# Hybrid four-mixer attention block: one engine empties the turned scores, differential values in feature pairs

## The chip, the core and the metric

One core of a Trainium2 chip runs the whole program. The metric is the device time of one execution in microseconds. Engines are named as in the profile: PE is TensorE (PEld its weight loads), DVE is VectorE, ACT is ScalarE, POOL is GpSimd, SP is SyncE.

## The reference, cut to what matters

Two layers. In each, normalised tokens (256 context and 512 latent, 1024 features) are projected into four groups of attention heads, whose outputs are concatenated and projected back; then comes a mixture of 16 experts. The four groups: A (4 heads, 64 wide, windowed, with a sink), B (4 heads, 96 wide), C (differential: 8 score heads of 32 in 4 pairs, values 64 wide), D (4 heads, 64 wide). Latent tokens read context and latent keys, context tokens only context keys; the second layer has no context queries. What the change is about:

```python
p = jax.nn.softmax(s, axis=-1)
o = jnp.einsum('bhgqk,bkhd->bqhgd', p.astype(v.dtype), v)
...
def diff_combine(o, lam_params, subln, layer):
    o = o.reshape(b, s_len, C_HEADS, 2, C_V)
    out = o[:, :, :, 0] - lam.astype(o.dtype) * o[:, :, :, 1]
    return merge_heads(rmsnorm(out, subln) * (1 - lam_init))
```

The group C is normalised per token and head after the two softmaxes are subtracted, so its outputs are needed with the token on the partition once.

## The kernel before, in words

Everything is f32. A layer is: input projections; attention over query tiles of 128 tokens (6 tiles in layer 0, of which the first two are context tiles with 256 keys; 4 in layer 1); a router; the experts, whose weights are loaded by SP through a ring of 1 MB slots. SP starts that ring for a layer when TensorE raises `open` (line 1084, after the scores of all tiles are issued).

Attention is one software pipeline, written out by `attention_plan` (line 126). A tile has 16 units, u0 to u15: A is u0 to u3, B u4 to u7, C u8 to u11 (two score slots each, one for each half of the difference), D u12 to u15. Step s = 16 i + u does four things on TensorE, in this order (lines 1023 to 1086): the scores of unit s into one of two PSUM tensors `psS` (two banks each); the turning of unit s-2 (`v`), up to six 128x128 transposes of its exponentials into `psT` (banks 4 and 5, 768 columns); the product with the values of unit s-3 (`pv`) into `psO` (bank 6); then small turns (line 791: "Q" turns parts of the next tile's queries, "T" the normalised output of C of the tile before) into the free end of bank 5, and two of the 16 pieces of the output projection of the tile before into bank 7 (line 826; steps 3 to 6 and 8 to 11, from `O_COUNT`). Which steps have small turns is set by `T_AT` and `Q_AT` (lines 57 to 59): T at u0; A, B0, B1, D, C1 at u5, u6, u7, u12, u13.

VectorE's queue in a step (lines 1891 to 1970): masks (A only), row maximum and negative bias `nb` of unit s (L1904 to L1914); its share of emptying `psT`, the columns from 512 on (L1923), or a bare increment of the semaphore `PTd` where there are none (L1925); reciprocals of row sums, or for C the mixing of the two exponentials (L1934 to L1943); the scaling of a finished group of four units (L1944 to L1959); the beginning and the end of C's normalisation (`norm_begin`, `norm_end`, lines 1874 to 1888; the power in between is on POOL). ScalarE's queue in a step (lines 1466 to 1503): the first 512 columns of `psT` (line 1474, semaphore `PTa`), the exponentials of unit s with their sums (L1489, recorded as L1266), every fourth step the copy of half of bank 6 (line 1499), then the small turns out of bank 5 (line 1301).

The waits that matter: the turning of unit v needs the exponentials of v, `PTa` and `PTd` of v-1, and the emptying of the last small turn (lines 1032 to 1046). Scores need the exponentials of the unit before last; those of C units and of u12 need the exponentials just before them (line 1009). A small turn needs `PTd` of the unit turned in its step (line 803). The values of units go three buffers round (`PT`, line 307).

Values of A, B and D: two units at a time, at odd u, as products with the value columns as the 64 stationary columns, one unit on each half of the array's columns; the result lies by feature. The reciprocals of their row sums are brought into the same layout by products with a broadcast `rr` (line 1070), four at a time at u = 2, 6 and 14. Values of C: one unit at a time, with the turned exponentials as the 128 stationary columns (line 1058); the result lies by token, and half of its columns are not used. VectorE scales it from bank 6 (L1952, L1953) into `OS` and normalises it there, and "T" turns it to lie by feature for the output projection.

Of the kernel before, what the change touches and what calls it, by code (L numbers as in the profile page):

```python
# [10 lines left out]
ALU = mybir.AluOpType  # L11
# [45 lines left out]
T_AT = 0  # L57
Q_PARTS = ("A", "B0", "B1", "D", "C1")
Q_AT = {5: "A", 6: "B0", 7: "B1", 12: "D", 13: "C1"}
# [90 lines left out]
def norm_steps(plan):  # L150

    return {n: entry[2] // TURNS for n, entry in enumerate(plan) if entry[2] is not None and entry[2] % TURNS == 11}
# [76 lines left out]
def backbone_program(nc, A, out):  # L229
    ctx = ExitStack()  # L230
    with ctx:
# [171 lines left out]
        once = {n: sem(n) for n in "open want gd gt gtev rbp rb fg fgev yh yl wb wo lgev pe_ex prb at dup dupT ffn_done xready fxn_sq fxn xr lp st xt xtd lgp lgpc xp done silu prod hp Cn bn qs S T oj oe nb PTa PTd rr Oc he y win0 win1 mixed Og xg cp".split()}  # L403
# [26 lines left out]
        def shared_groups(l, i, g):  # L430

            return 3 * (l * TT + i) + (0, 1, None, 2)[g] + 1
# [267 lines left out]
        def _(pe):  # L700
# [60 lines left out]
            for l in range(L):  # L761
# [29 lines left out]
                def turn(kind, i, name, values=None):  # L791
# [7 lines left out]
                    else:  # L799
                        b, col = 5, 256  # L800
                        pe.wait_ge(z["me"], n - 1)
                        if values is not None:
                            pe.wait_ge(z["PTd"], l * TT * TURNS + values + 1)
# [219 lines left out]
                for step, (s, v, pv, turns, pieces, ahead) in enumerate(PLANS[l]):  # L1023
# [7 lines left out]
                    if v is not None:  # L1031
# [7 lines left out]
                        if v:  # L1039
                            pe.wait_ge(z["PTa"], l * TT * TURNS + v)  # L1040
                            pe.wait_ge(z["PTd"], l * TT * TURNS + v)
# [9 lines left out]
                    if pv is not None:  # L1051
                        i, u = divmod(pv, TURNS)
                        pe.wait_ge(z["PTa"], l * TT * TURNS + pv + 1)
                        pe.wait_ge(z["PTd"], l * TT * TURNS + pv + 1)
                        kt = [k for k, _ in places_of(tiles[i], LAST_SLOT[u])]
                        if pv >= 4 and (u % 4 == 0 if 8 <= u < 12 else u % 4 == 1):
                            pe.wait_ge(z["Og"], 4 * (l * TT + i) + u // 4)
                        if 8 <= u < 12:
                            for n, k in enumerate(kt):
                                a, b = PT[pv % 3] + n * P, VV + k * 768 + VCOL[u]  # L1060
                                last = mm(psO[:, u % 4 * P:(u % 4 + 1) * P], ar[:, a:a + P], ar[:, b:b + P], n == 0, n == len(kt) - 1)
                            last.then_inc(z["O"], 1)
                        elif u % 2:
                            for n, k in enumerate(kt):
                                for h in range(2):
                                    a, b = PT[(pv - 1 + h) % 3] + n * P, VV + k * 768 + VCOL[u] + 64 * h
                                    last = mm(psO[64 * h:64 * h + 64, u % 4 // 2 * P:(u % 4 // 2 + 1) * P], ar[:, b:b + 64],
                                              ar[:, a:a + P], n == 0, n == len(kt) - 1)
                            last.then_inc(z["O"], 2)
                        if u % 4 == 2 and u // 4 != 2:  # L1070
                            pe.wait_ge(z["rr"], shared_groups(l, i, u // 4))
                            for n in range(4):
                                r0 = i % 2 * SLOTS + LAST_SLOT[u - 2] + n
                                mm(psO[n % 2 * 64:n % 2 * 64 + 64, (2 + n // 2) * P:(3 + n // 2) * P],
                                          view(rr, 0, P, r0, (0, 64)), ident[:, :])
                    for x in turns:
                        turn(*x, values=v)
                    for x in pieces:
                        output_piece(*x)
# [184 lines left out]
        def _(act):  # L1264
# [31 lines left out]
            for l in range(L):  # L1296
# [169 lines left out]
                for step, (s, v, pv, turns, pieces, ahead) in enumerate(PLANS[l]):  # L1466
                    if v is not None:
# [4 lines left out]
                        w = min(len(keys_of(tiles[i], LAST_SLOT[u])), 4) * P  # L1472
# [22 lines left out]
                    if pv is not None and pv % 4 == 3 and pv % TURNS // 4 != 2:  # L1495
# [88 lines left out]
        def _(dve):  # L1584
# [108 lines left out]
            for l in range(L):  # L1693
# [197 lines left out]
                for step, (s, v, pv, turns, pieces, ahead) in enumerate(PLANS[l]):  # L1891
# [328 lines left out]
```

## Time and profile before

| | us |
|---|---|
| median of three runs (lowest, highest) | 2220.06 (2217.28, 2224.57) |
| the profiled execution: time | 2215.74 |
| the profiled execution: span, first to last instruction | 2213.9 |
| attention, layer 0 (first scores to end of last turnings) | 273.6 to 617.3 |
| attention, layer 1 | 1431.8 to 1683.6 |

The mean granted TensorE clock is 0.974 of full speed. One f32 product or turning stands in the trace as one or two records; a pair of 12 products has 24 records, a single C unit's 6 products have 12. The time in a row is from the start of the first record to the end of the last; TensorE's next group often starts a little before that end. Weight loads (PEld) lie beside the products.

### The profile page before, as it was taken

The numbers are of one execution on the slowest core, as the hardware profiler recorded it, in microseconds if no ns is written. First come the engines' busy times: TensorE is split into PE (matmuls) and PEld (weight loads), VectorE is DVE, ScalarE is ACT, GpSimd is POOL, SyncE is SP. The second block draws the span as 40 slices with busy tenths as digits, with TensorE's granted clock in tenths as the row PEclk, the third lists the DMA queues.
The fourth block names the chain that finished last, engine by engine and source line by source line (L and its number), as shares of the span: only waits on it lengthen the run. The fifth ranks groups of instructions, "written<-read, shape, count | busy, mean of one in ns | idle before, by whom it ended". The sixth has DMA issues, their size and how long they took to land. (4 is left out here: it accounts for less than half of the span.)

```text
span 2213.9 us, 27681 instructions
## 1 busy us (share of the span) xinstructions
PE 2000.4 (90%) x10862; PEld 955.0 (43%) x10862; DVE 713.4 (32%) x1825; ACT 512.4 (23%) x1212; POOL 157.1 (7%) x155
## 2 busy tenths in 40 slices
PE   5999988999988999999999899889998698888875
PEld 3445454555543332323323556456555233333322
DVE  3322345666552100101001632366655202020203
ACT  3211144554441010100100421254444100000001
POOL 1101100000001001020100201000000000000000
PEclk9999979999999999999999999999999899999999
DMA  9832110000078999999999302100005999999995
GB/s 343 305 136 75 24 53 1 1 2 1 1 287 364 422 374 408 400 373 426 364 410 423 144 20 76 41 37 1 1 1 218 370 427 426 427 427 426 427 426 230
DMA packets 90938, 515.69 MB, mean 233 GB/s; under 512 B 10594, under 2 KB 15628, under 8 KB 36540
## 3 DMA queue, kind: packets, MB, share of 16 engines
q1 hardware_dynamic: 84496, 493.29, 54.9%
q0 software_dynamic: 4416, 15.21, 2.3%
q10 hardware_dynamic: 1900, 5.43, 0.6%
q8 instruction: 89, 1.46, 0.3%
q14 instruction: 37, 0.30, 0.0%
HBM read 498.69 MB, written 15.20 MB: 232 GB/s over the span
## 5 line engine op out<-in xcount | busy, mean ns | idle before, releaser
L702 PE MATMUL psS<-arena 128*64 128x512 f32 (+9 forms) x4552 | 1139.1, 557 | 66.4 <-DMA arena<-in_w_up 24.1
L702 PEld LDWEIGHTS psS<-arena 128*64 128x64 f32 (+4 forms) x4552 | 452.5, 159 | 663.1 <-issue 591.7
L705 PE MATMUL psT<-ident,arena 128*128 128x128 f32 (+1 forms) x1036 | 170.4, 287 | 79.1 <-DVE arena L1923 21.0
L1909 DVE TENSOR_REDUCE mx<-psS 128x1 f32<-128x768 f32 (+2 forms) x200 | 165.4, 827 | 160.3 <-PE psS L702 157.1
L1266 ACT ACTIVATE arena<-psT 128x512 f32<-128x512 f32 (+5 forms) x265 | 130.2, 493 | 304.8 <-PE psT L705 291.9
L2092 DVE TENSOR_TENSOR arena<-arena,psS 128x512 f32<-128x512 f32 x32 | 20.6, 684 | 549.4 <-PE psS L702 549.4
L1266 ACT ACTIVATE arena<-psS 128x128 f32<-128x128 f32 (+5 forms) x158 | 61.8, 421 | 571.7 <-PE psS L702 526.3
L705 PEld LDWEIGHTS psT<-ident,arena 128*128 128x128 f32 (+1 forms) x1036 | 117.5, 143 | 171.7 <-issue 110.1
L702 PE MATMUL psT<-arena 128*32 128x512 f32 x1536 | 174.5, 595 | 0.0
L1266 ACT ACTIVATE arena<-psS,nb 128x768 f32<-128x768 f32 (+2 forms) x200 | 158.6, 794 | 14.6 <-DVE nb L1914 13.0
L702 PE MATMUL psO<-arena 128*64 128x128 f32 (+2 forms) x1600 | 149.4, 293 | 0.0
L702 PE MATMUL psM<-arena 128*128 128x512 f32 x288 | 139.5, 610 | 0.6 <-issue 0.6
L627 POOL TENSOR_TENSOR pw<-pw 128x8 f32<-128x8 f32 x46 | 75.5, 1640 | 885.0 <-DVEq L1599 885.0
L702 PEld LDWEIGHTS psO<-arena 128*64 128x64 f32 (+1 forms) x1600 | 122.6, 158 | 18.7 <-issue 18.5
L1266 ACT ACTIVATE arena<-psO,modcol,eff 128x128 f32<-128x128 f32 (+1 forms) x63 | 28.3, 505 | 363.6 <-PE psO L705 363.6
L2106 DVE SCALAR_TENSOR_TENSOR arena<-psS,LG,arena 128x512 f32<-128x512 f32 x32 | 22.5, 746 | 235.9 <-PE psS L702 231.8
L702 PEld LDWEIGHTS psT<-arena 128*32 128x32 f32 x1536 | 45.1, 109 | 115.9 <-issue 114.4
L702 PEld LDWEIGHTS psM<-arena 128*128 128x128 f32 x288 | 49.9, 192 | 45.9 <-issue 45.8
L1266 ACT ACTIVATE output_high<-arena 128x512 fp32r<-128x512 f32 x22 | 12.6, 621 | 192.4 <-DVE arena L2106 192.4
L702 PE MATMUL psS<-arena,scm 128*32 128x512 f32 x320 | 43.4, 637 | 10.4 <-DMA arena<-in_w_mod 5.6
L702 PE MATMUL psS<-X,arena 128*64 128x512 f32 x96 | 43.5, 596 | 3.8 <-DMA tables<-in_w_up 3.0
L639 POOL COPY arena<-arena 64x256 f32<-64x256 f32 x30 | 12.7, 423 | 483.2 <-ACT arena L1266 483.1
(228 smaller groups left out, 1330.9 us busy)
## 6 DMA issues: line engine op xcount, KB each, us to landing
arena<-in_w_gate SPq DMA_DIRECT2D x117, 1024.0 KB, 17.4
arena<-in_w_up SPq DMA_DIRECT2D x116, 1024.0 KB, 18.8
arena<-in_w_down SPq DMA_DIRECT2D x116, 1024.0 KB, 25.9
arena<-in_w_mod SPq DMA_DIRECT2D x48, 1024.0 KB, 7.5
arena<-in_w_in SPq DMA_DIRECT2D x6, 2048.0 KB, 7.8
arena<-in_w_out SPq DMA_DIRECT2D x8, 512.0 KB, 7.8
arena<-in_w_out SPq DMA_DIRECT2D x2, 2048.0 KB, 15.9
normed_rows<-arena ACTq DMA_DIRECT2D x8, 512.0 KB, 8.1
```

The costliest lines, as they stand in the source:

```text
L627: nc.gpsimd.tensor_tensor(pw[:, 8:16], pw[:, 0:8], pw[:, 16:24], ALU.pow).then_inc(s_pout, 1)
L639: nc.gpsimd.tensor_copy(ar[64:128, a + 256:a + 512], ar[0:64, a:a + 256]).then_inc(z["qs"], 1)
L702: return nc.tensor.matmul(o, lhsT, rhs, start=start, stop=stop)
L705: return nc.tensor.transpose(o, in_, ident[0:n, 0:n])
L1266: return nc.scalar.activation(o, i, f, **kw)
L1909: link(V.reduce_max(mx[:, par:par + 1], view(S, 0, P, 0, (512, 2), (1, n)), axis=AX.XY))
L2092: last = V.tensor_tensor(ar[:, a:a + 512], ar[:, a:a + 512], bank(2 * g + h), ALU.mult)
L2106: last = V.scalar_tensor_tensor(ar[:, a:a + 512], bank(2 * g + h), LG[:, c:c + 1], gate((2 if g == 2 else 0) + h), ALU.mult, ALU.mult)
```

## The change

- ScalarE empties all columns of `psT`; VectorE's copy, its increment and the semaphore `PTd` are gone, and everything that waited for `PTd` waits for `PTa`.
- C's values are computed like those of the other groups: at u9 and u11, two units on the two column halves, by feature into the lower half of bank 6. ScalarE copies them out (the copy at the end of a group is now made for C too), TensorE transposes them back by token at the step whose `pv` is u12 (semaphore `Cf`), VectorE scales them from the upper half of bank 6, and the normalisation begins one step later (`norm_steps`).
- The reciprocals are taken in pairs of units instead of fours, and their broadcast products stand right behind the pair's values.
- "T" moves from u0 to u2, the turns A, B0 and B1 one step earlier (u4, u5, u6); in a step the pieces of the output projection now stand ahead of the small turns.

```diff
-T_AT = 0
+T_AT = 2
-Q_AT = {5: "A", 6: "B0", 7: "B1", 12: "D", 13: "C1"}
+Q_AT = {4: "A", 5: "B0", 6: "B1", 12: "D", 13: "C1"}
...
-    return {n: entry[2] // TURNS for n, entry in enumerate(plan) if entry[2] is not None and entry[2] % TURNS == 11}
+    return {n: entry[2] // TURNS for n, entry in enumerate(plan) if entry[2] is not None and entry[2] % TURNS == 12}
...
-            return 3 * (l * TT + i) + (0, 1, None, 2)[g] + 1
+            return 4 * (l * TT + i) + g + 1
+        def shared_pairs(l, i, u):
+            return 6 * (l * TT + i) + (u if u < 8 else u - 4) // 2 + 1
...
-                            pe.wait_ge(z["PTd"], l * TT * TURNS + values + 1)
+                            pe.wait_ge(z["PTa"], l * TT * TURNS + values + 1)
...
-                        if pv >= 4 and (u % 4 == 0 if 8 <= u < 12 else u % 4 == 1):
-                            pe.wait_ge(z["Og"], 4 * (l * TT + i) + u // 4)
-                        if 8 <= u < 12:
-                            for n, k in enumerate(kt):
-                                a, b = PT[pv % 3] + n * P, VV + k * 768 + VCOL[u]
-                                last = mm(psO[:, u % 4 * P:(u % 4 + 1) * P], ar[:, a:a + P], ar[:, b:b + P], n == 0, n == len(kt) - 1)
-                            last.then_inc(z["O"], 1)
-                        elif u % 2:
+                        if pv >= 4 and u % 4 == 1:
+                            pe.wait_ge(z["Og"], shared_groups(l, i, u // 4) - 1)
+                        if u % 2:
                             for n, k in enumerate(kt):
                                 for h in range(2):
                                     a, b = PT[(pv - 1 + h) % 3] + n * P, VV + k * 768 + VCOL[u] + 64 * h
                                     last = mm(psO[64 * h:64 * h + 64, u % 4 // 2 * P:(u % 4 // 2 + 1) * P], ar[:, b:b + 64],
                                               ar[:, a:a + P], n == 0, n == len(kt) - 1)
+                            if not 8 <= u < 12:
+                                pe.wait_ge(z["rr"], shared_pairs(l, i, u))
+                                for h in range(2):
+                                    r0 = i % 2 * SLOTS + LAST_SLOT[u] - 1 + h
+                                    last = mm(psO[64 * h:64 * h + 64, (2 + u % 4 // 2) * P:(3 + u % 4 // 2) * P],
+                                              view(rr, 0, P, r0, (0, 64)), ident[:, :])
                             last.then_inc(z["O"], 2)
-                        if u % 4 == 2 and u // 4 != 2:
-                            pe.wait_ge(z["rr"], shared_groups(l, i, u // 4))
-                            for n in range(4):
-                                r0 = i % 2 * SLOTS + LAST_SLOT[u - 2] + n
-                                mm(psO[n % 2 * 64:n % 2 * 64 + 64, (2 + n // 2) * P:(3 + n // 2) * P],
-                                          view(rr, 0, P, r0, (0, 64)), ident[:, :])
+                        elif u == 12:
+                            pe.wait_ge(z["Oc"], shared_groups(l, i, 2))
+                            for c in range(2):
+                                a = QN + tiles[i] * QNW + (4 + c) * P
+                                last = tr(psO[:, (2 + c) * P:(3 + c) * P], ar[:, a:a + P])
+                            last.then_inc(z["Cf"], 1)
+                    for x in pieces:
+                        output_piece(*x)
                     for x in turns:
                         turn(*x, values=v)
-                    for x in pieces:
-                        output_piece(*x)
...
-                        w = min(len(keys_of(tiles[i], LAST_SLOT[u])), 4) * P
+                        w = len(keys_of(tiles[i], LAST_SLOT[u])) * P
                         a = PT[v % 3]
                         a_(ar[:, a:a + w], psT[:, 0:w]).then_inc(z["PTa"], 1)
...
-                    if pv is not None and pv % 4 == 3 and pv % TURNS // 4 != 2:
+                    if pv is not None and pv % 4 == 3:
...
-                    if v is not None:
-                        i, u = divmod(v, TURNS)
-                        dve.wait_ge(z["T"], l * TT * TURNS + v + 1)
-                        if v >= 3:
-                            dve.wait_ge(z["O"], v - 2)
-                        w = len(keys_of(tiles[i], LAST_SLOT[u])) * P
-                        a = PT[v % 3]
-                        if w > 512:
-                            V.tensor_copy(ar[:, a + 512:a + w], psT[:, 512:w]).then_inc(z["PTd"], 1)
-                        else:
-                            dve.sem_inc(z["PTd"], 1)
...
-                        elif u % 4 == 3:
+                        elif u % 2:
                             dve.wait_ge(z["P"], s1 + 1)
                             if u < 4:
-                                link(V.tensor_tensor(rs[:, p1 - 3:p1 + 1], rs[:, p1 - 3:p1 + 1], esk[:, i % 2 * 4:i % 2 * 4 + 4], ALU.add))
-                            V.reciprocal(rr[:, p1 - 3:p1 + 1], rs[:, p1 - 3:p1 + 1]).then_inc(z["rr"], 1)
+                                e = i % 2 * 4 + u - 1
+                                link(V.tensor_tensor(rs[:, p1 - 1:p1 + 1], rs[:, p1 - 1:p1 + 1], esk[:, e:e + 2], ALU.add))
+                            V.reciprocal(rr[:, p1 - 1:p1 + 1], rs[:, p1 - 1:p1 + 1]).then_inc(z["rr"], 1)
...
+                    elif pv is not None and pv % TURNS == 12:
+                        i = pv // TURNS
                         p0 = i % 2 * SLOTS
...
+                        link(V.reciprocal(view(rr, 0, P, p0 + 8, (2, 4)), view(rs, 0, P, p0 + 8, (2, 4))))
+                        dve.wait_ge(z["Cf"], l * TT + i + 1)
+                        if i:
+                            dve.wait_ge(z["me"], turns_through(PLANS[l], ("T", i - 1, None)))
+                        V.tensor_tensor(ar[:, OS:OS + 256], bank(6, col=256, w=256), view(rr, 0, P, p0 + 8, (2, 4), (0, 64)),
+                                        ALU.mult).then_inc(z["Og"], 1)
```

## Rows read from the trace of the kernel before

**Rows 1.** The page, part 1: busy time, share of the span, instructions.

```profile
PE 2000.4 (90%) x10862; PEld 955.0 (43%) x10862; DVE 713.4 (32%) x1825; ACT 512.4 (23%) x1212; POOL 157.1 (7%) x155
```

**Rows 2.** Windows of the two attention stretches; the first row names the columns.

```profile
core 0: us, PE busy (x) PEld busy (x) DVE busy (x) ACT busy (x) POOL busy (x), PEclk, DMA share, GB/s
273.60:617.30 343.70, 310.69 (x2121) 195.06 (x2122) 201.57 (x511) 164.09 (x410) 22.92 (x38) 0.95 0.04 12
1431.80:1683.60 251.80, 228.69 (x1629) 146.12 (x1629) 157.49 (x365) 126.77 (x274) 14.75 (x24) 0.98 0.06 15
```

**Rows 3.** Waits of PE in layer 0's attention: us in total, times, longest us.

```profile
PE psT L705 <- DVE arena L1923: 10.6, 11, 2.0
PE psT L705 <- DVEq L1925: 10.1, 8, 2.7
...
PE psT L705 <- issue: 4.1, 3, 1.6
```

**Rows 4.** Waits of PE in layer 1's attention.

```profile
PE psT L705 <- DVE arena L1923: 10.5, 11, 2.0
...
PE psT L705 <- issue: 4.5, 3, 2.0
```

**Rows 5.** Timeline (start us, us, what): values of a pair, broadcasts, a C unit, pieces.

```profile
1521.08 1.53 PE L702 MATMUL psO<-arena 128*64 128x128 f32 x24
1522.54 1.98 PE L702 MATMUL psM<-arena 128*128 128x512 f32 x4
...
1526.11 0.66 PE L702 MATMUL psO<-ident,rr 128*64 128x128 f32 x8
...
1535.33 1.50 PE L702 MATMUL psO<-arena 128*128 128x128 f32 x12
...
1536.67 1.88 PE L702 MATMUL psM<-arena 128*128 128x512 f32 x4
```

**Rows 6.** Timeline: unit u9, from its scores to the next, and a 256-column emptying.

```profile
1524.45 0.93 PE L702 MATMUL psS<-arena 32*128 32x384 f32 x8
...
1526.22 0.60 ACT L1266 ACTIVATE arena<-psT 128x512 f32<-128x512 f32 x1 [2.60 <-PE psT L705]
...
1527.57 0.42 DVE L1923 COPY arena<-psT 128x256 f32<-128x256 f32 x1
1527.68 0.90 ACT L1266 ACTIVATE arena<-psS,nb 128x768 f32<-128x768 f32 x1
...
1528.72 0.93 PE L702 MATMUL psS<-arena 32*128 32x384 f32 x8
...
1542.01 0.38 ACT L1266 ACTIVATE arena<-psT 128x256 f32<-128x256 f32 x1
```

**Rows 7.** Timeline of PE: scores of u11 and u15, idle times, next tile's u4.

```profile
1533.76 0.93 PE L702 MATMUL psS<-arena 32*128 32x384 f32 x8
...
1548.20 0.92 PE L702 MATMUL psS<-arena 64*128 64x384 f32 x4
...
1551.95 0.84 PE L705 MATMUL psT<-ident,arena 128*128 128x128 f32 x6 [1.19 <-DVE arena L1923]
...
1556.21 0.41 PE L705 MATMUL psT<-ident,arena 128*128 128x128 f32 x2 [1.96 <-issue]
...
1560.03 0.73 PE L705 MATMUL psT<-ident,arena 128*128 128x128 f32 x5 [0.33 <-DVE arena L1923]
...
1565.35 1.46 PE L702 MATMUL psS<-arena 96*128 96x384 f32 x4
```

**Rows 8.** PE in u7 and u8: a middle tile, a last tile, and its window.

```profile
1518.74 0.40 PE L705 MATMUL psT<-ident,arena 128*96 128x128 f32 x2 [1.06 <-DVE arena L1923]
1519.41 0.93 PE L702 MATMUL psS<-arena 32*128 32x384 f32 x8 [0.28 <-ACT arena L1266]
...
580.84 0.93 PE L702 MATMUL psS<-arena 32*128 32x384 f32 x8 [1.73 <-ACT arena L1266]
...
582.61 2.83 PE L702 MATMUL psO<-arena 128*64 128x128 f32 x24
...
582.00:584.00 2.00, 2.00 (x20) 1.72 (x20) 1.93 (x5) 1.28 (x3) 0.00 (x0) 0.58 0.00 0
```

More of the change, by code:

```diff
@@ L401, in backbone_program @@
                      "P O mj me gp ge ce") for l in range(L)]
-        once = {n: sem(n) for n in "open want gd gt gtev rbp rb fg fgev yh yl wb wo lgev pe_ex prb at dup dupT ffn_done xready fxn_sq fxn xr lp st xt xtd lgp lgpc xp done silu prod hp Cn bn qs S T oj oe nb PTa PTd rr Oc he y win0 win1 mixed Og xg cp".split()}
+        once = {n: sem(n) for n in "open want gd gt gtev rbp rb fg fgev yh yl wb wo lgev pe_ex prb at dup dupT ffn_done xready fxn_sq fxn xr lp st xt xtd lgp lgpc xp done silu prod hp Cn bn qs S T oj oe nb PTa rr Oc Cf he y win0 win1 mixed Og xg cp".split()}
         for z in Z:
@@ L1040, in _ @@
                             pe.wait_ge(z["PTa"], l * TT * TURNS + v)
-                            pe.wait_ge(z["PTd"], l * TT * TURNS + v)
                             jobs = [x for p in PLANS[l][:step] for x in p[3]]
@@ L1944, in _ @@
-                    if pv is not None and pv % 4 == 3:
+                                e = i % 2 * 4 + u - 1
+                                link(V.tensor_tensor(rs[:, p1 - 1:p1 + 1], rs[:, p1 - 1:p1 + 1], esk[:, e:e + 2], ALU.add))
+                            V.reciprocal(rr[:, p1 - 1:p1 + 1], rs[:, p1 - 1:p1 + 1]).then_inc(z["rr"], 1)
+                    if pv is not None and pv % 4 == 3 and pv % TURNS != 11:
                         i, u = divmod(pv, TURNS)
-                        g = u // 4
-                        p0 = i % 2 * SLOTS
-                        if g == 2:
-                            dve.wait_ge(z["O"], pv + 1)
-                            if i:
-                                dve.wait_ge(z["me"], turns_through(PLANS[l], ("T", i - 1, None)))
-                            link(V.reciprocal(view(rr, 0, P, p0 + 8, (2, 4)), view(rs, 0, P, p0 + 8, (2, 4))))
-                            V.tensor_tensor(view(ar, 0, P, OS, (128, 2), (64, 2), (1, 64)),
-                                            bankv(6, 0, P, 0, (256, 2), (192, 2), (1, 64)),
-                                            view(rr, 0, P, p0 + 8, (4, 2), (2, 2), (0, 64)), ALU.mult).then_inc(z["Og"], 1)
-                        else:
-                            o = QN + tiles[i] * QNW + 2 * g * P
-                            dve.wait_ge(z["Oc"], shared_groups(l, i, g))
-                            V.tensor_tensor(ar[:, o:o + 256], ar[:, o:o + 256], bank(6, col=256, w=256), ALU.mult).then_inc(z["Og"], 1)
@@ new lines, in _ @@
+                        o = QN + tiles[i] * QNW + u // 4 * 2 * P
+                        dve.wait_ge(z["Oc"], shared_groups(l, i, u // 4))
+                        V.tensor_tensor(ar[:, o:o + 256], ar[:, o:o + 256], bank(6, col=256, w=256), ALU.mult).then_inc(z["Og"], 1)
+                    elif pv is not None and pv % TURNS == 12:
+                        i = pv // TURNS
+                        p0 = i % 2 * SLOTS
+                        link(V.reciprocal(view(rr, 0, P, p0 + 8, (2, 4)), view(rs, 0, P, p0 + 8, (2, 4))))
[4 more added lines that the diff above has]
+                                        ALU.mult).then_inc(z["Og"], 1)
```

1 line of the change is left out of this document (removed).

## The prediction, made before the changed kernel was run

> **What bounds it now.** I read the page's busy times first [rows 1]: TensorE is busy nine tenths of the span, VectorE and ScalarE a third or less. All that the diff touches lies in the two attention stretches, so I took the view by windows for those [rows 2]: 343.7 us in layer 0 and 251.8 us in layer 1, 596 us together, with a DMA share of 0.04 and 0.06. Nothing is being loaded there: the expert weights wait for the `open` semaphore that TensorE raises when the last scores are issued. So a microsecond won before that point moves everything behind it, and I count it in full.
>
> Inside the stretches TensorE is busy 310.7 and 228.7 us; some 56 us are idle, and the view of waits names their causes [rows 3, 4]. VectorE's copy of the last third of the turned exponentials (L1923), and the bare increment that stands in its place where a unit has at most 512 columns (L1925), cost 10.6 + 10.1 us in layer 0 and 10.5 us in layer 1; the "issue" rows (4.1 and 4.5 us) are the small turn "T", which waits for the same copy. That is 39.8 us. The temptation is to book them all as gain; a wait taken away only uncovers the next one, so I follow one latent tile through its 16 units (u0 to u15) in the timeline.
>
> **Part by part, for a latent tile with 768 keys.**
>
> *Values.* A single C unit's product takes 1.50 us and the next work starts 1.34 us after it; a pair on column halves takes 1.53 us and holds TensorE 1.46 us [rows 5]. Each pair of C units saves 2 x 1.34 - 1.46 = 1.22 us of TensorE, a tile 2.44 us, eight latent tiles 19.5 us. Added: two 128x128 transposes back by token, 0.4 us by the like turn in [rows 7].
>
> *Emptying.* ScalarE takes 0.60 us for 512 columns and 0.38 us for 256 [rows 6], so I take 0.60 + 0.22 = 0.82 us for 768 (lower bound 0.60, upper bound two copies, 0.60 + 0.38 = 0.98). VectorE loses its 0.42 us.
>
> *u8 to u10.* Here a ring bounds: both exponentials of a C unit must be done before the next scores. In u9 the copy starts at 1526.22, the second exponential at 1527.68 lasts 0.90 us, and the next scores start at 1528.72, 4.27 us after the last at 1524.45 [rows 6]. ScalarE works through that ring without a pause, so the longer copy makes it 4.27 + 0.22 = 4.5 us. The reciprocal broadcasts (0.66 us for four products, [rows 5]) go two by two behind the pairs: +0.3 us in u8 and in u10, where TensorE is the bound, and the 0.6 us that u9 loses is not got back, since the ring holds it. Together +0.8 us (bounds +0.2, if the ring hides the broadcasts, and +1.2).
>
> *u11 to u14.* From the scores of u11 (1533.76) to those of u15 (1548.20) it is 14.44 us [rows 7]. The singles' 2.44 us go. But the even units then have no values between one turning and the next. In u13 the small turn "C1" follows the turning at once and waits for the whole 0.82 us copy, about 1.0 us with the hand-over on both sides; and TensorE, earlier, waits, I estimate, some 0.7 us more for VectorE's mixing and for the evacuation of the small turns. Net -0.7 us (bounds -2.4 and 0). The last tile of a layer has no small turns there: -1.6 us; in layer 1's first tile, which waits for the ring anyway, I take -0.2.
>
> *u15 to the next u4.* 1548.20 to 1565.35 is 17.15 us, with 1.19 + 1.96 + 0.33 us of idle time on VectorE's copy [rows 7]. All three go. What is late next: C's normalisation now starts one step later (ScalarE's copy, two transposes, VectorE's product), and behind it on VectorE's queue stand the masks and maxima of u0 and u1; the exponential of u1 thus ends late, ScalarE's copy of u0 is queued behind that exponential, and "T" in u2 waits for the copy: 0.9 us. The turning in u3 then waits 0.6 us for ScalarE to empty "T". With the 0.4 us of transposes: 17.15 - 3.48 + 1.5 + 0.4 = 15.6, that is -1.6 us (bounds -3.1 and +0.3). Four transitions are like this; into the last tile, with fewer keys and less idle time, I take -1.0, twice.
>
> *u4 to u7.* Pieces before turns hide the waits of the query turns, but the 1.06 us before the "B1" turn in u7 [rows 8] bring nothing: the next scores wait there for the exponential of u7, which the longer copy delays by 0.2 us. With one turn more in u4 and 0.4 us of wait less in u5: +0.1 us a tile, +0.9 in layer 1's first.
>
> *Context tiles* (256 keys; copies unchanged). The 10.1 us of L1925 [rows 3] go, and the mask and maximum chain behind the normalisation gives part back: -6 us (bounds 0 and -10.1). *After a layer's last scores* the turning waits 0.82 us for ScalarE instead of up to 2.0 us for VectorE (the longest wait in [rows 3, 4]): -0.7 us, twice.
>
> Sum: u8 to u10 8 x 0.8 = +6.4; u11 to u14 -(5 x 0.7 + 0.2 + 2 x 1.6) = -6.9; u15 to u4 -(4 x 1.6 + 2 x 1.0) = -8.4; u4 to u7 +1.6; context -6; ends -1.4. Together **-14.7 us**.
>
> *The clock.* With "B1" moved to u6, u7 holds one unbroken idle time of about 1.9 us in place of 1.06 + 0.28 us with a turn between. In a layer's last tile, where no query turn stands there, it is 1.73 us, and behind it the granted clock is 0.58, partly at 1.2 GHz, and the pair takes 2.83 us [rows 8] instead of 1.53. With the broadcast also doubled I price that at 1.30 + 0.3 = 1.6 us. It could come in five more tiles: between 0 and +8 us. The 1.96 us before "T" [rows 7] were not followed by a lower clock, so I take half: +4 us.
>
> **Forecast:** -14.7 + 4 = -10.7 us. The profiled execution took 2215.7 us (2213.9 of span and 1.8 around it), 4.3 us under the median of 2220.06. It would become about 2205.0, and the median **2209.4 us**. With the clock's bounds its own range is 2203 to 2216.
>
> **Rivals.**
>
> *All the waits go.* If ScalarE's copy is never late, 39.8 us of waits and 19.5 us of values less 8 x 0.4 of transposes go: -56 us, 2164. For it: the rows 3 and 4 are that large and VectorE is rid of 0.42 us a step. Against it: in u9 the scores already wait for ScalarE, not for VectorE [rows 6]. A halfway case gives 2192. Chance 0.12.
>
> *The clock falls behind u7 in all five tiles:* +8 instead of +4, with up to 0.5 us in the small turns, gives 2213 to 2217. For it: both last tiles did so. Against it: 1.96 us elsewhere did not. Chance 0.20.
>
> *Slower: ScalarE's single copy becomes the hand-over of every step.* The turning of the next unit needs both banks empty; before, 0.60 us on ScalarE and 0.42 us on VectorE ran side by side. If 0.22 us is added in each of 8 x 16 steps, and not in u9 and u7 alone (where it is in the sum), that is 112 x 0.22 = +25 us: -10.7 + 25 = +14, 2234. It decides from about 80 of the 112 steps on, where 0.22 us each make up 10.7 + 6.7 us. For it: even units of C now have only the 0.93 us of scores [rows 6] between two turnings. Against it: in u3 to u11 of a tile pieces of 1.9 us [rows 5] lie over the copy. Chance 0.15. The Trainium skill speaks for this rival: "TensorEngine Tiling (Array Packing)", section "Performance Considerations", PSUM Bottleneck, advises to use both ScalarE and VectorE to empty PSUM. By that rule alone the change is a loss of the 2234 kind; the ring in u9 agrees with the rule, the long idle times behind VectorE's queue speak against it, and no row shows a 768-column copy.
>
> That the pairs do not run side by side can be left out: the pair's 24 records take 1.53 us, the single's 12 take 1.50 [rows 5].
>
> **How the numbers follow.** A measurement of this kernel can tell about 0.3% (6.7 us) from no change: faster is under 2213.4, slower over 2226.7. Forecast 0.53, of which 0.8 lies under 2213.4: 0.42 faster, 0.11 same. All waits go: 0.12 faster. Clock: 0.03 faster, 0.17 same. ScalarE: 0.14 slower, 0.01 same. So faster 0.57, same 0.29, slower 0.14. The range reaches down to the halfway case of the first rival (2192) and up to the point from which the slower one decides (2227); I let it out to 2190 and 2228. Outside lie about 0.06 below and 0.10 above.
>
> **What would show it.** Right: C pairs of 24 records and 1.5 us in two of four C units; a 768-column copy of about 0.82 us and no copy on VectorE; scores of u9 to u10 4.5 us apart; u11 to u15 about 13.7, u15 to u4 about 15.6 us; "T" still idle some 0.9 us, now behind ScalarE; an idle time near 1.9 us ahead of u8. Wrong: if PE's waits in the two stretches fall from about 57 us to under 25, the first rival holds; if turnings wait for ScalarE's copy in most steps, the third; if the context tiles do not shorten by some 6 us, that term falls.

## The result and the profile after

The changed kernel takes 2206.83 us (median of 5 runs, 2205.52 to 2210.39) beside 2219.07 us for the kernel before on the same chip: a ratio of 0.9944, with a 95% interval from 0.9931 to 0.9958, or 12 us less. The forecast was 2209.4 us. Its profiled execution took 2205.5 us, with a span of 2203.7 (before: 2213.9). Of these 10.2 us the two attention stretches, from their first scores to their last, give 6.9 (337.37 to 335.38 and 244.31 to 239.40 us). Another 2.9 lie directly behind the last scores, up to the turn "T" of the last tile (11.08 to 9.65 us in layer 0, 11.09 to 9.65 in layer 1). In work that the change does not touch, the first scores come 1.4 us earlier (they stand anywhere from 271.8 to 274.9 us in the kernels of this study), and the rest is 1.0 us longer.

First the page's busy times, to hold beside [rows 1]. TensorE lost 15.5 us and VectorE 36.0, ScalarE gained 19.8:

```profile
PE 1984.9 (90%) x10882; PEld 936.8 (43%) x10882; DVE 677.4 (31%) x1753; ACT 532.2 (24%) x1222; POOL 156.7 (7%) x155
```

The windows of the two attention stretches, the counterpart of [rows 2]. TensorE is busy 528.4 us in place of 539.4, but the granted clock is lower in both (0.92 for 0.95, 0.97 for 0.98):

```profile
core 0: us, PE busy (x) PEld busy (x) DVE busy (x) ACT busy (x) POOL busy (x), PEclk, DMA share, GB/s
272.10:612.60 340.50, 306.12 (x2134) 188.39 (x2134) 182.25 (x475) 174.38 (x416) 22.04 (x38) 0.92 0.04 12
1426.70:1676.20 249.50, 222.31 (x1680) 139.54 (x1681) 141.16 (x328) 137.75 (x281) 14.51 (x24) 0.97 0.07 22
```

TensorE's waits in layer 0 and then in layer 1 (us in total, times, longest), the counterpart of [rows 3, 4]. The 39.8 us behind VectorE's copy are gone. TensorE's scores waited for ScalarE before as well, in layer 0 and in layer 1:

```profile
PE psS L702 <- ACT arena L1266: 6.5, 10, 1.7
```

```profile
PE psS L702 <- ACT arena L1266: 6.9, 8, 2.0
```

After, the waits behind ScalarE are 50.7 us in place of 14.0 (these two rows and 0.6), so nearly all of what went has come back there:

```profile
PE psS L706 <- ACT arena L1269: 20.5, 17, 1.9
PE psT L709 <- ACT arena L1269: 7.1, 11, 1.0
PE psT L709 <- issue: 4.0, 6, 1.3
PE psT L709 <- DVE arena L1929: 2.0, 8, 0.6
```

```profile
PE psS L706 <- ACT arena L1269: 18.1, 14, 2.8
PE psT L709 <- ACT arena L1269: 5.0, 7, 1.0
PE psT L709 <- issue: 2.8, 5, 0.8
```

The timeline of a middle tile (layer 0, the fourth of its six), the counterpart of [rows 6, 7]. The 768-column copy takes 0.81 us; ScalarE goes from the copy straight to two exponentials (the row shown is the first), and the scores of u9 and u10 stand 4.40 us apart (forecast 4.5, before 4.27). In u13 the small turn "C1" waits 0.99 us (forecast 1.0), in u2 the turn "T" 0.79 us (forecast 0.9):

```profile
454.68 0.93 PE L706 MATMUL psS<-arena 32*128 32x384 f32 x8 [1.87 <-ACT arena L1269]
...
459.94 0.93 PE L706 MATMUL psS<-arena 32*128 32x384 f32 x8
...
461.71 0.81 ACT L1269 ACTIVATE arena<-psT 128x768 f32<-128x768 f32 x1 [2.68 <-PE psT L709]
462.42 0.90 ACT L1269 ACTIVATE arena<-psS,nb 128x768 f32<-128x768 f32 x1
...
464.34 0.93 PE L706 MATMUL psS<-arena 32*128 32x384 f32 x8 [0.95 <-ACT arena L1269]
...
479.85 0.41 PE L709 MATMUL psT<-ident,arena 128*128 128x128 f32 x2 [0.99 <-ACT arena L1269]
...
483.30 0.92 PE L706 MATMUL psS<-arena 64*128 64x384 f32 x4
...
494.59 0.41 PE L709 MATMUL psT<-ident,arena 128*128 128x128 f32 x2 [0.79 <-issue]
...
498.54 1.46 PE L706 MATMUL psS<-arena 96*128 96x384 f32 x4
```

And u8 of the next tile: behind the same 1.9 us of idle time ahead of u8, here the turning takes 1.54 us and the pair 2.41, where the tile above has 0.88 and 1.53. The granted clock is 0.56 from 518.20 to 521.90 us, so for most of that time at its lower level of 1.2 GHz, the counterpart of [rows 8]:

```profile
517.28 0.95 PE L706 MATMUL psS<-arena 32*128 32x384 f32 x8 [1.88 <-ACT arena L1269]
518.16 1.54 PE L709 MATMUL psT<-ident,arena 128*128 128x128 f32 x6
519.63 2.41 PE L706 MATMUL psO<-arena 128*64 128x128 f32 x24
```

Lengths read off TensorE's timelines, from scores to scores, in us (a middle latent tile of layer 0 unless told otherwise):

| stretch | before | after | forecast | measured |
|---|---|---|---|---|
| u8 to u11, clock not fallen | 14.35 | 14.91 | +0.8 | +0.56 |
| u11 to u15 | 14.44 | 13.70 | -0.7 | -0.74 |
| u11 to u15, last tile | 14.23 | 12.45 | -1.6 | -1.78 |
| u15 to the next u4 | 16.87 | 15.24 | -1.6 | -1.63 |
| u15 to u4 of the last tile | 15.12 | 13.69 | -1.0 | -1.43 |
| u4 to u8 | 19.07 | 18.74 | +0.1 | -0.33 |
| first scores to the third tile's u4 (context) | 98.01 | 100.20 | -6 | +2.2 |
| last scores to the last tile's "T" (twice) | 11.08 | 9.65 | -0.7 | -1.43 |
| clock behind u7, middle tiles | none of 5 fallen | 2 of 5 | half of 5, 1.6 each | 16.53, 16.48 (+1.6 each) |

So the latent tiles came out nearly as they were followed, the context tiles did not. Two things were open: what the context tiles were held by, and which parts of the change carry the 12 us.

### The profile page after: what moved, and what is told of

The parts are those of the page before. It is cut to its first block and busy times, and to the rows that moved or that the text cites. A ratio compares the mean times of both kernels' runs of the same rounds, so it can differ in the third digit from the quotient of the medians.

```text
span 2203.7 us, 27261 instructions
## 1 busy us (share of the span) xinstructions
PE 1984.9 (90%) x10882; PEld 936.8 (43%) x10882; DVE 677.4 (31%) x1753; ACT 532.2 (24%) x1222; POOL 156.7 (7%) x155
## 5 line engine op out<-in xcount | busy, mean ns | idle before, releaser
L706 PEld LDWEIGHTS psS<-arena 128*64 128x64 f32 (+4 forms) x4552 | 447.9, 158 | 679.9 <-issue 592.6
L1269 ACT ACTIVATE arena<-psT 128x768 f32<-128x768 f32 (+7 forms) x265 | 152.6, 577 | 283.5 <-PE psT L709 268.9
L706 PE MATMUL psO<-arena 128*64 128x128 f32 (+1 forms) x1600 | 125.3, 297 | 0.0
L706 PEld LDWEIGHTS psO<-arena 128*64 128x64 f32 (+1 forms) x1600 | 96.8, 146 | 22.9 <-issue 22.7
L706 PE MATMUL psS<-tables,arena 128*64 128x512 f32 x96 | 44.1, 603 | 2.9 <-DMA arena<-in_w_down 1.6
```

The lines of the kernel that those rows point to most:

```text
L706: return nc.tensor.matmul(o, lhsT, rhs, start=start, stop=stop)
L1269: return nc.scalar.activation(o, i, f, **kw)
```

## The experiments

Ratios are to the kernel before, timed beside it; an expectation in us is held against the ratio times 2219.

**Two engines again.** VectorE's copy back in the changed kernel.

```diff
+                        if w > 512:
+                            V.tensor_copy(ar[:, a + 512:a + w], psT[:, 512:w]).then_inc(z["PTd"], 1)
+                        else:
+                            dve.sem_inc(z["PTd"], 1)
...
-                        w = len(keys_of(tiles[i], LAST_SLOT[u])) * P
+                        w = min(len(keys_of(tiles[i], LAST_SLOT[u])), 4) * P
```

> The changed kernel, but VectorE again empties the columns from 512 on (with the semaphore for it); pairs for C, turns and broadcasts stay as changed. Theory (the gain of ScalarE alone is that nothing waits for VectorE's queue): the waits behind VectorE come back, above all around the normalisation in u15 to u3, so 8 to 14 us over the changed kernel's 2206.8, that is 2215 to 2221; u9 to u10 goes back from 4.40 to about 4.27 us. Rival (two engines side by side empty faster, 0.60 instead of 0.82 us, and this decides in most steps): 3 to 12 us under it, 2195 to 2204.

Measured: 1.0011 [0.9997, 1.0024], 2221 us; u9 to u10 4.27 us. The theory held, at the upper end of its range: everything else of the change, without ScalarE alone, gains nothing. The timeline in u2 of layer 0's fifth tile shows the price: a turning waits 2.16 us for VectorE's copy (L1928), and the pair behind it takes 2.68 us because the clock has fallen too (granted clock 0.54 from 498.01 to 500.50 us).

```profile
497.34 0.74 PE L709 MATMUL psT<-ident,arena 128*128 128x128 f32 x5 [2.16 <-DVE arena L1928]
498.01 2.68 PE L706 MATMUL psO<-arena 128*64 128x128 f32 x24
```

**ScalarE alone, and nothing else**, in the kernel before.

```diff
-                        w = min(len(keys_of(tiles[i], LAST_SLOT[u])), 4) * P
+                        w = len(keys_of(tiles[i], LAST_SLOT[u])) * P
...
-                            V.tensor_copy(ar[:, a + 512:a + w], psT[:, 512:w]).then_inc(z["PTd"], 1)
```

> The kernel before, but ScalarE empties all columns of the turned exponentials; values of C, reciprocals and turns stay as before. Theory: the 39.8 us of waits behind VectorE's copy go, but most come back behind ScalarE: 4 to 13 us under the 2219 of the kernel before, 2206 to 2215. Rival (the single copy is the hand-over of every step): 2225 to 2234. Rival (all waits go): about 2180.

Measured: 1.0032 [1.0020, 1.0044], 2226 us: slower. My theory fell, and the time lies in the rival's range, but not by the rival's mechanism. A hand-over longer by 0.22 us in every step would show in u4 to u8, and that is 19.10 us there (before 19.07); u11 to u15 even fell to 14.13. What grew is u0 to u4, from 15.2 to 17.9 and 19.0 us. ScalarE's and VectorE's timelines between two tiles show why:

```profile
492.72 0.43 DVE L1884 TENSOR_TENSOR arena<-arena,gC 128x256 f32<-128x256 f32 x1
...
494.02 0.96 DVE L1907 TENSOR_REDUCE mx<-psS 128x1 f32<-128x768 f32 x1
```

```profile
495.46 0.88 ACT L1264 ACTIVATE arena<-psS,nb 128x768 f32<-128x768 f32 x1
...
496.34 0.37 ACT L1264 ACTIVATE arena<-psT 128x256 f32<-128x256 f32 x1
```

```profile
493.35 0.41 PE L705 MATMUL psT<-ident,arena 128*128 128x128 f32 x2 [0.38 <-DVEq L1886]
...
496.86 1.51 PE L705 MATMUL psT<-ident,arena 128*128 128x128 f32 x6 [2.25 <-ACT arena L1264]
...
502.19 2.83 PE L702 MATMUL psO<-arena 128*64 128x128 f32 x24
```

"T" (493.35) stands in u0. ScalarE empties it only at 496.34, behind the exponential of u0, which waits for masks and maximum that stand on VectorE's queue behind the end of C's normalisation (492.72). The next turning waits 2.25 us for that, and then the clock has fallen (granted clock 0.50 from 496.86 to 505 us): the pair takes 2.83 us.

**"T" in u2**, with ScalarE alone and without.

```diff
-T_AT = 0
+T_AT = 2
```

> The kernel before with ScalarE emptying alone (as in the second run of this study) and the small turn T moved from u0 to u2; nothing else. Theory (ScalarE alone pays only if T does not stand at u0, where it waits for the normalisation and holds the turnings of u15 and u0 behind it): u0 to u4 of a middle tile falls from 17.9 to 19.0 us to 13.4 to 14.5, u8 to u11 stays at 14.5; 15 to 25 us less than ScalarE alone (ratio 1.0032), that is a ratio of 0.992 to 0.997, 2203 to 2214 beside a kernel before of 2220. Rival (C's pairs and the moved query turns are needed too): u0 to u4 stays over 16 us, ratio 0.999 or more.

> The kernel before with the small turn T moved from u0 to u2; VectorE still empties its share. Theory (the waits behind VectorE's copy stay): u0 to u4 of a middle tile 14.0 to 15.2 us in place of 15.2, ratio 0.996 to 1.000. Rival (T's place alone was the cost, and the emptying does not matter): u0 to u4 13.4 to 14 us and a ratio as with ScalarE alone and T moved, 0.992 to 0.995.

Measured: with ScalarE alone 0.9944 [0.9928, 0.9960], without 0.9973 [0.9961, 0.9986]; u0 to u4 of a middle tile 13.67 and 14.36 us. Both theories held. The four kernels in one table:

| | T in u0 | T in u2 |
|---|---|---|
| both engines empty | 1 | 0.9973 |
| ScalarE alone | 1.0032 | 0.9944 |

Taking VectorE out costs 0.3% with "T" in u0 and gains 0.3% with "T" in u2. These two edits together give the whole change's ratio, 0.9944; beside them the other parts (pairs, earlier query turns, reciprocals by twos) add up to nothing. Beside both engines and "T" in u2 they even cost 0.4% (0.9973 to 1.0011, the first run).

The two kernels come to the same time in different ways. Here are the windows of layer 1, from its first scores to its last, for the kernel before, ScalarE alone with "T" in u2, and the changed kernel:

```profile
1431.80:1676.11 244.31, 223.23 (x1575) 142.12 (x1575) 152.13 (x349) 123.77 (x268) 13.11 (x23) 0.98 0.06 16
```

```profile
1429.05:1667.22 238.17, 221.14 (x1574) 140.51 (x1574) 135.39 (x296) 130.37 (x268) 12.82 (x23) 0.99 0.06 16
```

```profile
1426.76:1666.16 239.40, 213.00 (x1580) 131.59 (x1580) 135.71 (x312) 132.29 (x271) 12.87 (x23) 0.97 0.06 16
```

With the two edits alone TensorE's idle time falls (21.1 to 17.0 us) and its busy time hardly changes. In the changed kernel its busy time falls by 10.2 us, and 5.3 us of that come back as idle time (21.1 to 26.4).

**C's values one unit at a time**, in the changed kernel.

```diff
-                        if u % 2:
+                        if 8 <= u < 12:
+                            for n, k in enumerate(kt):
+                                a, b = PT[pv % 3] + n * P, VV + k * 768 + VCOL[u]
+                                last = mm(psO[:, u % 4 * P:(u % 4 + 1) * P], ar[:, a:a + P], ar[:, b:b + P], n == 0, n == len(kt) - 1)
+                            last.then_inc(z["O"], 1)
+                        elif u % 2:
```

> The changed kernel, but C's values one unit at a time by token as before, without the copies and turns back, normalisation one step earlier; ScalarE still empties alone and the turns stand as changed. Theory (in u11 to u14 the saved products only uncover waits, and the later normalisation costs the wait of T): middle tiles come out 0.5 to 1.5 us shorter or equal, last tiles 1 us longer, so -4 to +3 us against the changed kernel: 2203 to 2210. Rival (the pairs are where the gain comes from, 8 x 2.0 us of products less the turns back): 2219 to 2223.

Measured: 0.9970 [0.9959, 0.9981], 2212 us, between the two. The pairs are worth 0.26%, but little of that is their products: u11 to u15 of a middle tile is 14.13 us with singles and 13.70 with pairs, 0.43 us for 2.44 us of products saved; the rest is waits uncovered, as the forecast had it. Last tiles gain 1.43 us, a little more than the 1 us expected. What the theory missed is the clock: with singles it fell behind u7 in all seven latent tiles that have pieces of the output projection (16.45 to 16.49 us from u8 to u11), in the changed kernel in four. In the profiled executions the two attention stretches are 6.9 us longer with singles: 4.7 by these three falls, 4.7 in u11 to u15 of all latent tiles, less 2.5 in the context stretch, where the granted clock is 0.86 with singles and 0.80 with pairs. Why it fell more often behind u7 is not explained by the run.

**Query turns back at u5, u6, u7.**

```diff
-Q_AT = {4: "A", 5: "B0", 6: "B1", 12: "D", 13: "C1"}
+Q_AT = {5: "A", 6: "B0", 7: "B1", 12: "D", 13: "C1"}
```

> The changed kernel with the query turns A, B0, B1 back at u5, u6, u7 (still behind the pieces). Theory (the unbroken idle time of 1.9 us ahead of u8 is what the clock sometimes falls behind): the idle time is split again, no pair behind u8 takes over 2 us in the middle tiles, -1 to -4 us: 2203 to 2206. Rival (the fall does not depend on the turn in between): one to three slow pairs in the middle tiles remain and the time is within 2 us of 2206.8.

Measured: 0.9910 [0.9895, 0.9926], 2199 us, the theory's direction and twice its size. TensorE in u7 and u8:

```profile
453.33 0.40 PE L709 MATMUL psT<-ident,arena 128*96 128x128 f32 x2 [0.99 <-ACT arena L1269]
454.21 0.93 PE L706 MATMUL psS<-arena 32*128 32x384 f32 x8 [0.49 <-ACT arena L1269]
...
455.87 1.53 PE L706 MATMUL psO<-arena 128*64 128x128 f32 x24
```

0.99 and 0.49 us with a turn between, 1.48 us in place of 1.88, and no fall in any middle tile. In the profiled execution four falls less (in layer 0's second, third, fifth and last tile) give 6.4 us. In the last tile, though, the idle time ahead of u8 is 1.87 us in both kernels, so its 1.6 us are not shown to be the turns' doing. The move of the query turns was the part of the change that cost.

**Reciprocals and broadcasts in fours again.**

```diff
-                            if not 8 <= u < 12:
-                                pe.wait_ge(z["rr"], shared_pairs(l, i, u))
+                        if u % 4 == 2 and u // 4 != 2:
+                            pe.wait_ge(z["rr"], 3 * (l * TT + i) + (0, 1, None, 2)[u // 4] + 1)
+                            for n in range(4):
```

> The changed kernel with the reciprocals and their broadcasts in fours again, at u6, u10 and u2 of the next tile's steps as before. Theory (broadcasts behind the pairs cost TensorE 0.3 us in u8 and u10, and leave u9, where the ring hides them): u8 to u11 of a middle tile 14.91 to about 14.3 us, and where the clock falls behind u7 it still does: -3 to -6 us, 2201 to 2204. Rival (u8 to u10 hidden by ScalarE's ring anyway): within 2 us of 2206.8.

Measured: 0.9955 [0.9939, 0.9970], 2209 us: no difference from 0.9944. u8 to u11 did fall, to 14.47 us, so 0.44 of the +0.56 us there are the broadcasts, 0.22 us for two; but u4 to u8 rose by 0.35, to 19.09. (In the code the fours stand in u5, u9 and u1; the expectation names the step after.) Four products in u5 cost 0.78 us by the lengths of that step (3.78 and 4.56 us), two each in u4 and u6 cost 0.44; in u9 the ring hides the four. The theory looked at one half of the tile only.

**Added products in the first context tile**, against the low clock. The first kernel adds whole 512-column products, the second 256-column ones.

```diff
+FILL = {7: 2, 8: 1, 9: 3, 11: 2, 12: 1, 13: 1, 14: 1, 16: 1, 17: 1}
...
+                    if l == 0 and s in FILL:
+                        for _ in range(FILL[s]):
+                            mm(bank(7), ident[:, :], modrow[:, 0:512])
```

> The changed kernel with 13 added products (identity by a 512-column row block, into the unused bank 7; results not used) in the idle times of layer 0's first context tile, in steps 7 to 9, 11 to 14, 16 and 17. Theory (the context tiles failed to get shorter only because the granted clock fell behind the idle times around u9): the stretch from 299.6 to 326.9 us stays above a granted clock of 0.8, the first scores to tile 2's u4 take 92 to 96 us in place of 100.2, the time goes to 2199 to 2203. Rival (the context tiles are held by ScalarE and the masks whatever the clock): the clock may rise, but the stretch takes 99 to 104 us and the time is 2206 to 2211.

> The changed kernel with 9 added products of half that width (identity by 256 columns, 0.47 us each at full clock by the 0.94 us of a 512-column one; results not used), so that they fit into the idle times of the first context tile: two in step 7, one in 8, three in 9, two in 11, one in 12. Theory (the clock is what the context tiles lost): the granted clock stays high from u8 to u15, that tile takes 24 to 26.5 us from u4 to its end in place of 29.7, and the time goes to 2200 to 2204. Rival (ScalarE's hand-over holds these steps at either clock): 28.5 to 30.5 us, time 2205 to 2210.

Measured: 0.9973 [0.9961, 0.9985] and 0.9939 [0.9924, 0.9954]. The first could not decide: a 512-column product takes 0.94 us, twice what I had reckoned for an idle time, so the clock stood at 1.00 from u8 to u15 and the added work filled what that gave (the context stretch took 103.3 us, 3.0 of the 3.1 us more in its first four units, ahead of all added products). The second fits. The windows from u8's scores to the end of the first context tile, for the kernel before, the changed one and this one:

```profile
293.94:309.94 16.00, 13.45 (x108) 9.68 (x108) 10.66 (x39) 8.95 (x33) 1.59 (x4) 0.79 0.00 1
```

```profile
294.85:314.70 19.85, 16.02 (x111) 10.10 (x111) 10.24 (x40) 9.75 (x35) 1.59 (x4) 0.62 0.00 1
```

```profile
294.54:310.42 15.88, 13.88 (x124) 9.00 (x124) 10.02 (x40) 9.63 (x34) 1.58 (x4) 1.00 0.00 1
310.42:322.62 12.20, 9.34 (x56) 5.43 (x55) 6.18 (x23) 5.27 (x21) 1.64 (x1) 0.75 0.01 2
```

With the clock held at 1.00 the changed kernel needs 15.88 us where it took 19.85: so 4.0 us were the clock, and from u4 on the tile takes 25.8 us in place of 29.7, as the theory said. Without its idle times the clock stays up. But the total, 2206 us, is the rival's: the clock fell further on, behind an idle time of 1.84 us in the second tile (second row: 0.75), and the context stretch as a whole took 98.21 us, no less than the 98.01 of before. Of the 4.0 us, 1.9 were lost in the second tile, and 1.6 behind u7 of the fourth, where the clock fell in this kernel and not in the changed one. So holding the clock in one tile is not enough, and the clock is only half of the miss. The other half is in TensorE's waits in the whole context stretch, before and after:

```profile
PE psT L705 <- DVEq L1925: 9.9, 7, 2.7
PE psS L702 <- ACT arena L1266: 3.9, 6, 1.1
```

```profile
PE psS L706 <- ACT arena L1269: 8.7, 7, 1.8
PE psT L709 <- ACT arena L1269: 2.9, 5, 0.8
PE psT L709 <- issue: 1.3, 1, 1.3
```

The 9.9 us behind VectorE's bare increment are gone; ScalarE took over 8.7 + 2.9 - (3.9 + 0.6) = 7.1 of them (0.6 is a smaller row of before) and "T" 1.3.

**Two pieces of the output projection into the hole ahead of u8.** The step u7 has no values; u6 has a pair, a turn and two pieces.

```diff
-O_COUNT = {3: 2, 4: 2, 5: 2, 6: 2, 8: 2, 9: 2, 10: 2, 11: 2}
+O_COUNT = {3: 2, 4: 2, 5: 2, 7: 2, 8: 2, 9: 2, 10: 2, 11: 2}
```

> The changed kernel with the two pieces of the output projection of step 6 moved to step 7, behind the turning there. Theory (the 1.9 us ahead of u8 is a real hole that ScalarE's longer chain leaves, and the clock falls only behind it): the hole is filled in the seven tiles that have pieces, u4 to u8 of a middle tile 18.74 to 17.0 to 17.6 us, no pair over 2 us behind u8; less 0.5 us a tile because VectorE's two additions stand ahead of the maxima of u8: -10 to -15 us, 2192 to 2197. Rival (step 6 without pieces uncovers the copy of u4, and the wait only moves a step ahead): within 3 us of 2206.8.

Measured: 0.9853 [0.9835, 0.9870], 2186 us: 20 us below the changed kernel's ratio, where the theory had 10 to 15.

```profile
445.67 1.88 PE L706 MATMUL psM<-arena 128*128 128x512 f32 x4
447.71 0.93 PE L706 MATMUL psS<-arena 32*128 32x384 f32 x8 [0.15 <-ACT arena L1269]
...
449.37 1.53 PE L706 MATMUL psO<-arena 128*64 128x128 f32 x24
```

The hole is 0.15 us. u4 to u8 fell from 18.74 to 16.96 us, 14.0 us in the eight tiles that have pieces (the second context tile is one of them: it takes 42.8 us in place of 46.1), and no pair in these tiles is slow, which is five falls less, or 8.0 us; layer 1's first tile, which has none, gave 3.1 back by an earlier fall. The 0.5 us set aside for VectorE did not come: u8 to u11 is 14.91 us as in the changed kernel.

**Both together**, the large added products and the pieces in u7.

> Both the added products of the run above in the first context tile and the two pieces moved to step 7. Theory: the two gains lie in different tiles and add up, 2185 to 2194. Rival (either is taken back by the other's clock): no better than the better one alone.

Measured: 0.9857 [0.9841, 0.9874]: no better than the pieces alone. The rival held; the added products give nothing.

**The pieces spread by where TensorE waits.**

```diff
-O_COUNT = {3: 2, 4: 2, 5: 2, 6: 2, 8: 2, 9: 2, 10: 2, 11: 2}
+O_COUNT = {3: 2, 4: 2, 5: 2, 7: 2, 8: 1, 9: 3, 10: 1, 11: 2, 13: 1}
```

> The changed kernel with the pieces of the output projection spread by where TensorE waits: steps 3, 4, 5, 7 two each, 8 one, 9 three, 10 one, 11 two, 13 one. Theory (u8 and u10 are bound by TensorE's own 5.26 us and u9 by the ring's 4.4; the small turn C1 waits 1.0 us in u13 and a piece of 0.94 us fits over it): u8 and u10 to about 4.4 us, u9 to about 4.5, u11 to u15 unchanged at 13.7, so 1.6 us less in each of seven tiles than with the pieces moved to step 7 alone (2187.8): 2175 to 2180. Rival (ScalarE's ring holds u8 and u10 near 5 us as soon as TensorE is faster): 2184 to 2188.

Measured: 0.9789 [0.9775, 0.9803], 2172 us by the ratio (the median is 2174.67). The theory's mechanism held, and the gain is a little larger than it said: u11 to u15 fell too, by 0.28 us in a middle tile. The scores of u8 to u11:

```profile
446.23 0.93 PE L706 MATMUL psS<-arena 32*128 32x384 f32 x8 [0.16 <-ACT arena L1269]
...
450.72 0.93 PE L706 MATMUL psS<-arena 32*128 32x384 f32 x8
...
455.12 0.93 PE L706 MATMUL psS<-arena 32*128 32x384 f32 x8
...
459.52 0.93 PE L706 MATMUL psS<-arena 32*128 32x384 f32 x8
```

u8, u9 and u10 now take 4.49, 4.40 and 4.40 us, in place of 5.26, 4.40 and 5.26, and with no idle time ahead of u9, u10 and u11: TensorE's work is spread as the ring lets it through. In u13 a piece covers the 0.99 us of "C1". The same instructions in another order gain 34 us on the changed kernel by the two ratios.

## Why the prediction was right, and where it was not

The time, 2206.8, lies 2.6 us under the forecast, and its steps can be held to the table above. That the sum came out so close is in part luck: one term missed by 8.2 us, and smaller misses of the other sign made up for it.

- *Values, emptying, u9's ring, u11 to u15, u15 to u4:* right in sign and nearly in size. The rule that the forecast followed, that a wait taken away uncovers the next, is what kept it from the 56 us of the first rival: TensorE's waits in the two stretches did not fall under 25 us, and not at all: the rows above sum to about 60, where some 56 us were idle before. What fell is its busy time, by 11.0 us. And what was won moved everything behind it in full: from layer 0's last "T" to layer 1's first scores it is 809.7 us before and 809.6 after.
- *u8 to u10:* 0.56 us in place of 0.8. With the broadcasts back in fours 0.12 remain, the longer copy in the ring (estimated 0.22), and 0.44 are the broadcasts (estimated 0.6). The ring is not ScalarE's alone, as the forecast read it: ScalarE is idle for 2.60 us ahead of its copy, until the turning is done [rows 6].
- *u4 to u8:* +0.1 forecast, -0.33 measured. With the broadcasts in fours it is 19.09, so the gain is theirs: the forecast had counted what they add in u8 and u10 and what they leave in u9, but not that four leave u5 (0.78 us) where two and two come to u4 and u6 (0.44).
- *Clock behind u7:* half of five tiles at 1.6 us forecast; two of five came, at 1.6 us. The query turns at their old steps gave 7.5 us back, which is more than the term of 4, because the last tile of layer 0 and the second context tile fell no more either.
- *Ends:* -0.7 us twice forecast, -1.43 twice measured. The turning behind the last scores waits 0.73 us (before, 2.0), which makes 1.1 of the 1.43 us; the rest lies behind it:

```profile
1668.83 0.85 PE L709 MATMUL psT<-ident,arena 128*128 128x128 f32 x6 [0.73 <-issue]
```

- *Context tiles:* **this step failed.** "The 10.1 us of L1925 go, and the mask and maximum chain ... gives part back: -6 us". Measured +2.2, a miss of 8.2. TensorE's idle time fell by 1.7 us only (98.01 - 83.30 busy = 14.7, 100.20 - 87.23 = 13.0) and not by 6, since ScalarE's hand-over took the place of VectorE's: 4.3 of the miss. The other 3.9 are TensorE's own busy time (83.3 to 87.2), because the clock stood lower for longer. The forecast weighed the clock behind u7 alone. Held up in the first tile, it gave 4.0 us back there, and most of that was lost again further on. Part of the 8.2 is not the change's: 1.6 us of it (1.4 of them busy time) stand in the first four units of the first tile, 11.28 us at a granted clock of 0.87 before and 12.84 at 0.77 after. The kernel with "T" in u2 alone has the same plan there as the kernel before, and it takes 12.76 us at 0.77.
- *The slower rival*, ScalarE as the hand-over of every step, did not come: u4 to u8 did not grow. The runs show where its case would have been real: ScalarE alone with "T" in u0 is slower (1.0032). The rule of the Trainium skill that the forecast weighed ("TensorEngine Tiling (Array Packing)", section "Performance Considerations", PSUM Bottleneck: use both ScalarE and VectorE to empty PSUM) agrees with these runs for "T" in u0 and disagrees for "T" in u2, where ScalarE alone is 0.9944 and both engines 0.9973.

What the forecast did not see at all is that ScalarE alone pays only together with "T" in u2: it summed them by stretches of a tile, which gave the right sum, in part by luck, but it could not have said that "T" in u2 and ScalarE alone carry all of it, while the pairs' gain and the cost of the earlier query turns cancel (0.9970 without the one, 0.9910 without the other).

Left open: why the clock falls behind u7 in one tile and not in the next (below). What holds the second context tile is answered in part: with the pieces in u7 it takes 42.8 us, with the pieces spread 40.5, in place of 46.1. Not tested is whether the moved pieces gain as much without C's pairs, or in the kernel before.

## What to carry to other kernels

When an engine is taken out of a hand-over, look at what stands on the remaining engine's queue between its copies: a small result that is emptied behind an exponential (here "T") can turn a gain of 0.3% into a loss of 0.3%, and moving it two steps settles that. Then look for steps in which TensorE waits with work at hand in the neighbouring step: two pieces moved from u6 to u7, and one each from u8, u10 into u9 and u13, gained 0.9% and 0.6%, each as much as the whole change or more, without one instruction more or less. Here the hole ahead of u8 cost its own 1.7 to 1.9 us, and in 32 of 52 tiles another 1.6 us by the clock behind it.

## What the runs showed of the hardware

- In the 14 kernels (one profiled execution of each), in the latent tiles that have pieces, TensorE's idle time directly ahead of u8 was either 1.70 to 1.88 us or under 0.5 us. Behind the long one u8 to u11 was 1.6 us longer in 32 of 52 tiles (turning 1.54 us for 0.88, pair up to 2.83 us for 1.53); behind the short one in none of 46. The same tile of the same schedule falls in one kernel and not in another, so the length of the last idle time alone does not settle it; nor did I find what does.
- In the first context tile the clock falls at the scores of u10 in both kernels, behind 0.90 us of idle time before and 1.57 us after. Before, it was back after 7 us; after, it stayed at its lower level for 27 us, with TensorE busy 25.71 of them, until the first pieces of the output projection. The windows of before (the first two) and after:

```profile
298.65:305.60 6.95, 6.54 (x43) 4.93 (x44) 5.54 (x21) 3.48 (x13) 0.00 (x0) 0.53 0.00 0
305.60:313.00 7.40, 5.55 (x45) 3.80 (x44) 3.98 (x13) 3.90 (x14) 3.22 (x5) 0.96 0.00 1
```

```profile
299.64:326.94 27.30, 25.71 (x133) 15.71 (x134) 13.43 (x50) 12.27 (x44) 3.23 (x5) 0.50 0.01 2
```

- ScalarE empties 256, 640 and 768 f32 columns of PSUM (128 partitions, medians in the changed kernel) in 0.38, 0.70 and 0.81 us, which is near the estimate of 0.82 us by the difference between 512 and 256 columns.
